# A two-path decoder layer on eight cores: four blocks loaded ahead of the role branch, and gamma and beta spread by four products instead of transfers

## The chip, the cores and the metric

The kernel runs on the 8 cores of one Trainium2 chip. There is no exchange between cores. The metric is the device time in microseconds (us) of the slowest core, less is better.

## What is computed

One layer (DEPTH = 1, D = 2048) on a prompt of 512 rows and on 8 decode sequences of 8 rows each. All data is fp32.

```
proj = x @ w_in                     -> u_a, gate_a (1024 each), u_b, gate_b, m_a, m_b (2048 each)
y_a  = ((windowed means of u_a, 4 groups, minus u_a) @ pool_w) * pool_scale * silu(gate_a)
xc   = causal 4-tap convolution of u_b + conv_b
r, i = sigmoid(xc @ lru_wa + lru_ba), sigmoid(xc @ lru_wx + lru_bx)    (16 blocks of 128 channels)
a    = exp(-8 r softplus(-lru_L));   h_t = a_t h_(t-1) + sqrt(1 - a_t^2) i_t xc_t
y_b  = h * silu(gate_b)
merged = sigmoid(m_a + b0) * (y_a @ w_proj_a) + sigmoid(m_b + b1) * (y_b @ w_proj_b)
y = layernorm(2^0.25 x + merged @ w_out) * ln_g + ln_b
```

The outputs are y for both batches and the last rows of u_a, u_b and h as the new states. ln_g is the gamma and ln_b the beta of the code.

## The kernel before, in words

**Roles.** Each core owns 64 rows of the prompt. Cores 0 to 6 have the role "long": the recurrence over h needs all rows before, so each takes a window of 512 rows (448 of history and its own 64) through u_b, convolution, gates and scan, and does the rest for its own 64 rows. Core 7 has the role "short": the first 64 rows of the prompt and the 64 decode rows, with no history. Both programs are in one kernel. Every engine loads a word `role` and branches (`by_role`, L1337): the long program follows the comparison directly, the short one stands behind it and is jumped to. What stands ahead of the branch is done by all cores: SP issues the load of `role` and of the first u_b block (L1347, L1350), PE does six warm-up products of zeros.

**Blocks.** All weights stream through a ring of places in the buffer `raw`, 128 partitions x 1024 floats (512 KB) each, by transfers that SP issues in the order of `plan.blocks`. `Plan` writes out that order and PE's order of steps by hand-made rules: for each of 16 tiles of u_b (128 channels) eight ticks, between them "row" blocks of the other matrices (gate_b, u_a, gate_a, m_a, proj_a, m_b, proj_b) that need only the core's own rows, and at the end the blocks of proj_b with h = 6, 7 and the 32 "pair" blocks of w_out. A u_b tile has two blocks (`UB_PARTS`). Long cores also load x as 8 blocks (x0 to x7), one for each tick of the first tile. `ranks` gives each block a place: four places for u_b, 16 for rows and x on a long core (14 on the short one), and once u_b is done, `tail_raw` places more in memory that x had (12 and 3). SP waits with `block_used` until the block that was in the place has been used.

**Splitting.** For fp32 precision at the fast rate, u_b and x on long cores are split by ACT into a rounded part `hi` (L770) and by DVE into the rest `lo` (L928), and PE does three products (L611 to L613); the short core does so for row blocks (L661 to L663). The other products are plain fp32 (L674), which the trace records as two passes each. On a long core each row block's two products go to the two halves of the output partitions, so they run at the same time.

**The own rows of x.** Long cores: POOL copies them out of the x blocks to `x_own` (L1275). The short core: SP loads `x_own` in four transfers (L532) right after the branch and ahead of the second u_b block.

**The end on a long core.** The last tile's gates (L623 to L625), its recurrence on DVE and ACT, then the last proj_b blocks, the turning of the merged rows (L737), the pair blocks, and the norm: statistics on DVE (L1072, L1183), a product with `fold` that adds the two halves (L750), and for each of two halves of 512 columns two DVE operations, (z - mean) * gamma and then * rstd + beta (L1196, L1197). `z` is 128 x 1024: partitions 0 to 63 hold columns 0 to 511 and 1024 to 1535 of y, partitions 64 to 127 the others. Gamma and beta must so stand in each of 64 partitions. POOL loads them with four transfers of 64 x 1024 floats that read one row for 64 partitions (`norm_load`, L1245 to L1248): gamma to `bias` after the first part of proj_b 0, beta after the last proj_b row of panel 0, just behind `fold`. The short core loads gamma and beta in its own way (L1300), which stays.

Of the kernel before, what the change touches and what calls it, by code (L numbers as in the profile page):

```python
# [52 lines left out]
UB_RAW, UB_HI, AHEAD = 4, 2, 6  # L53

# [9 lines left out]
BANK_UB, BANK_R, BANK_I, BANK_ROW, BANK_TURN = (0, 1), 2, 3, (4, 5), (6, 7)  # L64

# [46 lines left out]
class Plan:  # L112
# [3 lines left out]
    def __init__(self, r):  # L116
# [104 lines left out]
    def row(self):  # L221
# [24 lines left out]
    def ranks(self):  # L246
# [20 lines left out]
        ub, rows = list(range(UB_RAW)), list(range(UB_RAW, self.r.ring))  # L267
        raw, before = self.places(("u_b", "row", "x"), {"u_b": ub, "row": rows, "x": rows})
# [13 lines left out]
        self.raw, self.raw_before, streamed, self.raw_count = raw, before, {}, {}  # L282
# [97 lines left out]
ROLES = (LONG, SHORT)  # L380


def inputs_of(r):
# [3 lines left out]
    if not r.older:  # L387
        s |= {"x_own": (P, DT, r.xo)}
    else:
        s |= {"x": (X_PARTS, P, X_K * r.u)}  # L390
    if r.halves:
        s |= {"norm": (2, 2, 1, PW), "fold": (P, P)}
# [19 lines left out]
def allocate(nc, ctx, r, raw):  # L412

    b = {"raw": raw}
    b["lo"] = put(nc, ctx, r.name, "lo", [P, r.ring, HALF], F32R)
    b["hi"] = put(nc, ctx, r.name, "hi", [P, (0 if r.raw_ub else UB_HI) + r.row_hi, HALF], F32R)
# [34 lines left out]
    if r.samples:  # L451
# [4 lines left out]
           [("tail_raw", [P, r.tail_raw, HALF]), ("m_s", [P, DT, r.tok]), *([("beta", [P, PW]), ("fold", [P, P]), ("off", [P, 1])] if r.halves else [("z", [P, D])]),  # L456
            ("stats", [P, PANELS, 6]), ("moments", [P, 2]), ("var", [P, 1]), ("dev", [P, 1]), ("rstd", [P, 1]), ("shift", [P, 1])])
# [13 lines left out]
    "role_landed warm_zero warm table_loaded x_own_landed0 x_own_landed1 x_own_landed2 x_own_landed3 "  # L471
# [6 lines left out]
    "rest_step out_step z_stats eps_ready moments_ready moments_folded fold_landed var_ready dev_ready shift_ready scaled pool_scaled normed last_normed "  # L478
# [39 lines left out]
def x_own_landed(s):  # L518
    return s.x_own_landed0, s.x_own_landed1, s.x_own_landed2, s.x_own_landed3


FIRST_STREAMED = 1
# [5 lines left out]
def sync_program(sp, nc, r, b, plan, s, io, landed):  # L528

    def x_own(part):  # L530
# [964 lines left out]
```

## Time and profile before

| | us |
|---|---|
| runs (3): median | 457.75 |
| the profiled execution's own time | 457.95 |
| its span on core 3, the slowest | 456.1 |
| shortest span (core 2) | 450.9 |
| PE busy on core 3 | 422.5 (93%) |
| DVE, ACT, POOL busy on core 3 | 243.4, 180.6, 32.7 |

The page is of core 3. PE is the matrix engine, PEld its weight loads, DVE, ACT and POOL the others; SPq, ACTq and POOLq are queues that issue transfers. In rows of windows the columns are the stretch, its length, busy us and number of records of PE, PEld, DVE, ACT and POOL, then the granted PE clock as a share of full, the mean busy share of the 16 DMA engines and the GB/s that they moved. In rows of a timeline the bracket at the end is the idle time before and what ended it. The chain of waits is followed back from the last instruction; "issue" in it is time for which the profile shows no wait. L numbers are lines of the kernel before.

### The profile page before, as it was taken

To read this page: it belongs to the slowest core of one execution; us is meant where nothing else is said; L and a number is where in the kernel's file an instruction comes from. 1 tells how busy PE (TensorE), PEld (TensorE's weight loads), DVE (VectorE), ACT (ScalarE), POOL (GpSimd) and SP (SyncE) were. 2 spreads that over 40 slices of the span, in tenths; PEclk is the share of its full clock that TensorE was granted. 3 is DMA by queue.
4 is the path that set the end of the run, shared out by engine and by line. 5 is a ranking of instruction groups with operands and counts; after the bars stand their busy time and mean duration, and the time that the engine had idled before them with its cause. 6 is when DMAs were issued, how large, how long until landed. Compare 5 with 4: busy or idle time off the path is not lost.

```text
span 456.1 us, 5247 instructions; the slowest of 8 cores (450.9 to 456.1 us)
## 1 busy us (share of the span) xinstructions
PE 422.5 (93%) x1862; PEld 235.5 (52%) x1862; DVE 243.4 (53%) x363; ACT 180.6 (40%) x241; POOL 32.7 (7%) x69
## 2 busy tenths in 40 slices
PE   6689999999999999999999999999999998699960
PEld 2447465385747475656564747474838383123210
DVE  2547645545374747473748474747464845652113
ACT  3433362343544461516553626364444444320000
POOL 1220101010000000010101010100000100110000
PEclk9898999999999999999999999999999999979995
DMA  6999999997999999889998999999999899999942
GB/s 193 329 341 343 306 347 322 329 319 215 294 304 322 306 283 300 286 284 306 341 336 298 308 298 299 330 332 305 338 284 341 263 349 325 346 306 336 331 187 52
DMA packets 40259, 137.26 MB, mean 301 GB/s; under 512 B 4835, under 2 KB 7043, under 8 KB 40098
## 3 DMA queue, kind: packets, MB, share of 16 engines
q1 hardware_dynamic: 36946, 131.56, 88.7%
q10 hardware_dynamic: 2688, 3.56, 2.4%
q0 software_dynamic: 592, 1.73, 1.4%
q8 instruction: 17, 0.28, 0.3%
q14 instruction: 16, 0.13, 0.1%
HBM read 136.21 MB, written 0.62 MB: 300 GB/s over the span
## 4 chain that ended last, share of the span: by engine, by line
PE 81%; DMA 8%; DVE 4%; SPq 2%; ACT 2%; issue 2%; DVEq 0%; ACTq 0%
PE ps L674 34%; PE ps L611 13%; PE ps L613 12%; PE ps L612 12%; DMA sb_all_raw<-ub_w 4%; DMA sb_long_tail_raw<-row_w 4%; PE ps L623 2%; PE ps L625 2%; PE ps L624 2%; PE ps L686 2%; SPq L552 1%; PE ps L737 1%; PE ps L697 1%; DVE sb_long_val L1102 1%; SPq L560 1%
## 5 line engine op out<-in xcount | busy, mean ns | idle before, releaser
L674 PE MATMUL ps<-sb_all_raw,sb_long_x_own 128*64 128x512 f32 x512 | 115.0, 596 | 0.0
L611 PE MATMUL ps<-sb_long_x_s,sb_long_hi 128*128 128x512 f32 x256 | 104.3, 408 | 9.2 <-DVE sb_long_x_s L928 6.4
L613 PE MATMUL ps<-sb_long_x_s,sb_long_lo 128*128 128x512 f32 x256 | 102.6, 401 | 0.0
L612 PE MATMUL ps<-sb_long_x_s,sb_long_hi 128*128 128x512 f32 x256 | 102.4, 400 | 0.0
L674 PEld LDWEIGHTS ps<-sb_all_raw,sb_long_x_own 128*64 128x64 f32 x512 | 36.7, 137 | 68.3 <-issue 67.8
L611 PEld LDWEIGHTS ps<-sb_long_x_s,sb_long_hi 128*128 128x128 f32 x256 | 48.9, 191 | 34.2 <-issue 8.9
L613 PEld LDWEIGHTS ps<-sb_long_x_s,sb_long_lo 128*128 128x128 f32 x256 | 48.8, 191 | 11.8
L612 PEld LDWEIGHTS ps<-sb_long_x_s,sb_long_hi 128*128 128x128 f32 x256 | 48.9, 191 | 11.1
L928 DVE TENSOR_TENSOR sb_long_lo<-sb_all_raw,sb_long_hi 128x1024 fp32r<-128x1024 f32 x32 | 39.1, 1222 | 24.1 <-ACT sb_long_hi L770 24.1
L993 DVE SCALAR_TENSOR_TENSOR sb_long_gx<-sb_long_i_tanh,sb_long_conv_x 128x512 f32<-128x512 f32 x16 | 11.1, 693 | 56.3 <-ACT sb_long_i_tanh L812 56.3
L770 ACT ACTIVATE sb_long_hi<-sb_all_raw 128x1024 fp32r<-128x1024 f32 x32 | 33.4, 1046 | 9.6 <-DMA sb_all_raw<-ub_w 4.9
L977 DVE SCALAR_TENSOR_TENSOR sb_long_conv_x<-sb_long_conv_ext,sb_long_params,sb_long_conv_x 128x512 f32<-128x512 f32 x48 | 35.9, 748 | 1.4
L1215 POOL TENSOR_TENSOR sb_long_small_lo<-sb_long_small_raw,sb_long_small_hi 128x256 fp32r<-128x256 f32 x16 | 14.7, 920 | 281.2 <-ACT sb_long_small_hi L786 281.2
L811 ACT ACTIVATE sb_long_r_tanh<-ps,sb_long_bias_ri 128x512 f32<-128x512 f32 x16 | 11.0, 690 | 57.5 <-PE ps L625 52.9
L794 ACT ACTIVATE sb_long_conv_ext<-ps 128x512 f32<-128x512 f32 x16 | 9.6, 599 | 53.1 <-PE ps L613 48.6
L804 ACT ACTIVATE sb_long_conv_x_hi<-sb_long_conv_x 128x512 fp32r<-128x512 f32 x16 | 10.1, 630 | 50.4 <-DVE sb_long_conv_x L977 50.4
L674 PE MATMUL ps<-sb_all_raw,sb_long_yb_s 128*64 128x512 f32 x104 | 24.0, 613 | 4.3 <-DVE sb_long_val L1102 4.3
L836 ACT ACTIVATE sb_long_low<-ps 64x512 f32<-64x512 f32 x18 | 10.7, 594 | 33.2 <-PE ps L674 32.7
L1102 DVE TENSOR_TENSOR sb_long_val<-ps,sb_long_low 64x512 f32<-64x512 f32 x18 | 12.2, 680 | 20.8 <-ACT sb_long_low L836 20.7
L1004 DVE SCALAR_TENSOR_TENSOR sb_long_root<-sb_long_decay,sb_long_root 128x512 f32<-128x512 f32 x16 | 11.1, 693 | 18.9 <-ACT sb_long_root L824 18.8
L824 ACT ACT_TABLE_LOAD x16 | 20.5, 1283 | 0.3
L1033 DVE TENSOR_TENSOR_SCAN sb_long_root<-sb_long_decay,sb_long_gx 128x512 f32<-128x512 f32 x16 | 19.6, 1224 | 0.5
(111 smaller groups left out, 407.4 us busy)
## 6 DMA issues: line engine op xcount, KB each, us to landing
sb_all_raw<-row_w SPq DMA_DIRECT2D x190, 512.0 KB, 13.3
sb_all_raw<-ub_w SPq DMA_DIRECT2D x32, 512.0 KB, 11.3
sb_long_tail_raw<-row_w SPq DMA_DIRECT2D x18, 512.0 KB, 18.2
sb_all_raw<-long_x SPq DMA_DIRECT2D x8, 512.0 KB, 10.8
sb_long_small_raw<-lru_w ACTq DMA_DIRECT2D x15, 128.0 KB, 6.5
sb_long_pool_w<-pool_w ACTq DMA_DIRECT2D x1, 1024.0 KB, 14.7
sb_long_bias<-b_merge SPq DMA_DIRECT2D x8, 128.0 KB, 7.6
sb_long_silu_a<-long_x_rows POOLq DMA_DIRECT2D x1, 512.0 KB, 6.2
```

The costliest lines, as they stand in the source:

```text
L611: pe.matmul(out, hi, b.x_s[:, k, 0:r.u], start=k == 0, stop=False)
L612: pe.matmul(out, hi, b.x_s[:, k, r.u:], start=False, stop=False)
L613: ins = pe.matmul(out, lo, b.x_s[:, k, 0:r.u], start=False, stop=k == DT - 1)
L674: ins = pe.matmul(out, x, w, start=begin, stop=end)
L770: act.activation(dst, src, ACT.Copy).then_inc(s.hi_ready, 1)
L824: act.activation(b.root[:, :], b.half[:, :], ACT.Sqrt, scale=0.25).then_inc(s.root_ready, 1)
L928: dve.tensor_tensor(dst, src, f32(hi), ALU.subtract).then_inc(s.dve_lo, 1)
L977: ins = dve.scalar_tensor_tensor(out=b.conv_x[:, :], in0=b.conv_ext[:, k:k + X], scalar=col(CONV_W + k * DT), in1=b.conv_x[:, :], op0=ALU. ...
L993: dve.scalar_tensor_tensor(out=b.gx[:, :], in0=b.i_tanh[:, :], scalar=1.0, in1=b.conv_x[:, :], op0=ALU.add, op1=ALU.mult).then_inc(s.gated, 1)
L1033: dve.tensor_tensor_scan(b.root[:, :], b.decay[:, :], b.gx[:, :], 0.0, ALU.mult, ALU.add).then_inc(s.h_ready, 1)
L1102: dve.tensor_tensor(b.val[0:tok, u % 2, :], src, b.low[0:tok, :], ALU.add).then_inc(s.row_val, 1)
L1215: pool.tensor_tensor(b.small_lo[:, :], b.small_raw[:, :], f32(b.small_hi[:, :]), ALU.subtract).then_inc(s.small_lo, 1)
```

## The change

**Ahead of the branch** SP now issues four blocks, not one: u_b block 0, two blocks of x (`x_head`) to the last two places of the ring (18 and 19), and u_b block 1. On long cores these are x0 and x1; the first tile's order of blocks becomes u_b 0, x0, x1, u_b 1, x2 to x7, and the ring's places for rows and x are turned so that x0 and x1 fall on 18 and 19. On the short core, whose ring has 18 places, they are all of its x, 128 rows x 2048, and `x_own` is a view of places 18 and 19 for good; its four transfers and their semaphores are gone.

**Gamma and beta on long cores.** `norm_load` and its four transfers are gone. One transfer of 8 partitions x 1024 floats, issued by ACT at the end of the first tile, brings the 4 + 4 panels of 512 and a selecting matrix of ones and zeros into `bias[0:8]`. A new PE step `norm` ahead of the first proj_b block with h = 6 makes four fp32 products of it (8 partitions deep, 128 output partitions, 512 columns) into PSUM banks 0 to 3; DVE reads gamma and beta from there.

The diff, cut to its core:

```diff
+HEAD_X = 2
...
+BANK_GAMMA, BANK_BETA = (0, 1), (2, 3)
+NORM_ROWS = 2 * PANELS
...
-                if t % (UB_TICKS // UB_PARTS) == 0:
+                if n == 0 and t == 0:
+                    self.block(("u_b", 0, 0))
+                    for part in range(HEAD_X if r.older else 0):
+                        self.block(("x", part))
+                    self.block(("u_b", 0, 1))
+                elif n and t % (UB_TICKS // UB_PARTS) == 0:
                     self.block(("u_b", n, t * UB_PARTS // UB_TICKS))
-                if n == 0 and r.older:
+                if n == 0 and r.older and t >= HEAD_X:
                     self.block(("x", t))
                 self.step(("u_b", n, t))
...
+            if self.r.halves and self.units[u] == PROJ_B_LAST[0] and h == PROJ_B[1][0]:
+                self.step(("norm",))
...
+        if self.r.older:
+            rows = rows[-HEAD_X:] + rows[:-HEAD_X]
...
-        self.raw, self.raw_before, streamed, self.raw_count = raw, before, {}, {}
+        streamed = {} if self.r.older else {HEAD_PLACE + i: 1 for i in range(HEAD_X)}
+        self.raw, self.raw_before, self.raw_count = raw, before, {}
...
+HEAD_PLACE = max(r.ring for r in ROLES) - HEAD_X
...
+    if not r.older:
+        put(nc, ctx, r.name, "x_head", [P, HEAD_X, HALF])
+        b["x_own"] = raw[:, HEAD_PLACE:HEAD_PLACE + HEAD_X, :].rearrange("p a (k n) -> p (a k) n", n=r.xo)
...
-        b["gamma"] = b["bias"][:, :, :].rearrange("p a n -> p (a n)")
+        b["beta"] = b["gamma"] = b["z"]
...
-    def x_own(part):
-        k = own_tiles(part)
-        sp.dma_start(b.x_own[:, k, :], io[r.name + "_x_own"][:, k, :]).then_inc(x_own_landed(s)[part], 16)
...
-        if not r.older and block == ("u_b", 0, 1):
-            for part in range(OWN_PARTS):
-                x_own(part)
...
+    def norm():
+
+        pe.wait_ge(s.norm_landed, 16)
+        pe.wait_ge(s.ub_copied, DT)
+        pe.wait_ge(s.i_ready, DT)
+        for i, bank in enumerate(BANK_GAMMA + BANK_BETA):
+            ins = pe.matmul(ps[:, bank, :], b.bias[0:NORM_ROWS, 1, i * P:(i + 1) * P], b.bias[0:NORM_ROWS, 0, :], start=True, stop=True)
+        ins.then_inc(s.norm_spread, 1)
+        return ins
...
+            if r.halves:
+                act.dma_start(b.bias[0:NORM_ROWS, :, :].rearrange("p a n -> p (a n)"), io[r.name + "_norm"]).then_inc(s.norm_landed, 16)
...
-        dve.wait_ge(s.norm_landed, 64)
+        dve.wait_ge(s.norm_spread, 1)
         for q in range(PANELS // 2):
             cols = slice(q * PANEL, (q + 1) * PANEL)
             z = b.z[:, cols]
-            then(dve.scalar_tensor_tensor(out=z, in0=z, scalar=b.shift[:, 0:1], in1=b.gamma[:, cols], op0=ALU.subtract, op1=ALU.mult), s.rest_step)
-            dve.scalar_tensor_tensor(out=z, in0=z, scalar=b.rstd[:, 0:1], in1=b.beta[:, cols], op0=ALU.mult, op1=ALU.add).then_inc(s.normed, 1)
+            then(dve.scalar_tensor_tensor(out=z, in0=z, scalar=b.shift[:, 0:1], in1=ps[:, BANK_GAMMA[q], :], op0=ALU.subtract, op1=ALU.mult), s.rest_step)
+            dve.scalar_tensor_tensor(out=z, in0=z, scalar=b.rstd[:, 0:1], in1=ps[:, BANK_BETA[q], :], op0=ALU.mult, op1=ALU.add).then_inc(s.normed, 1)
...
-    def norm_load(to, which):
-
-        for a, lanes in enumerate((slice(0, OWN), slice(OWN, P))):
-            pool.dma_start(to[lanes, :], io[r.name + "_norm"][which, a].partition_broadcast(OWN)).then_inc(s.norm_landed, 16)
...
-            if i == plan.at["end", plan.at["unit", "proj_b", 0, 0]]:
-                pool.wait_ge(s.row_val, plan.at["unit", "m_b", PANELS - 1, 0] + 1)
-                norm_load(b.gamma, 0)
...
-                norm_load(b.beta, 1)
...
-            for j in range(FIRST_STREAMED):
-                place = plans[0].raw[j]
-                sp.dma_start(raw[:, place, :], io["ub_w"][j]).then_inc(landed[place], 16)
+            sp.dma_start(raw[:, 0, :], io["ub_w"][0]).then_inc(landed[0], 16)
+            for i in range(HEAD_X):
+                sp.dma_start(raw[:, HEAD_PLACE + i, :], io["x_head"][i]).then_inc(landed[HEAD_PLACE + i], 16)
+            sp.dma_start(raw[:, 1, :], io["ub_w"][1]).then_inc(landed[1], 16)
             by_role(sp, sync_program, io, landed)
...
+            norm = np.zeros((NORM_ROWS, 2 * PANEL), f)
+            norm[:, :PANEL] = np.concatenate([a["ln_g"], a["ln_b"]]).reshape(NORM_ROWS, PANEL)
+            for lane in range(NORM_ROWS):
+                norm[lane, PANEL + lane * OWN:PANEL + (lane + 1) * OWN] = 1
+            mine |= {"norm": norm, "fold": np.tile(np.eye(OWN, dtype=f) / 2, (2, 2))}
```

SP, the first transfers, on a long core (`role_sb` is the role word; `ub_w` are u_b blocks, `long_x` blocks of x). Before:

```order
L1347 DMA role_sb<-role 1x1
L1350 DMA sb_all_raw<-ub_w 128x1024
L1339 TENSOR_LOAD role_sb [waits role_landed]
L1339 ISA x2
L1340 COMPARE_AND_BRANCH
L552 DMA sb_all_raw<-long_x 128x1024 x3
L554 DMA sb_long_params<-params 128x136
L555 DMA sb_long_small_raw<-lru_w 128x256
L556 DMA sb_long_keep<-long_keep 128x8
L552 DMA sb_all_raw<-long_x 128x1024
L558 DMA sb_all_raw<-ub_w 128x1024
```

and now:

```order
L1358 DMA role_sb<-role 1x1
L1359 DMA sb_all_raw<-ub_w 128x1024
L1361 DMA sb_all_raw<-x_head 128x1024 x2
L1362 DMA sb_all_raw<-ub_w 128x1024
L1350 TENSOR_LOAD role_sb [waits role_landed]
L1350 ISA x2
L1351 COMPARE_AND_BRANCH
L560 DMA sb_all_raw<-long_x 128x1024
L562 DMA sb_long_params<-params 128x136
L563 DMA sb_long_small_raw<-lru_w 128x256
L564 DMA sb_long_keep<-long_keep 128x8
L560 DMA sb_all_raw<-long_x 128x1024 x5
```

x0, x1 and the second u_b block have moved ahead of the load of the role and of the comparison; the second u_b block, which was behind x3, is now ahead of x2.

SP, the first transfers of the short program, behind the branch. Before:

```order
L1340 UNCONDITIONAL_BRANCH [waits rows_stored,pool_stored,y_stored]
L532 DMA sb_short_x_own<-short_x_own 128x512 x4
L558 DMA sb_all_raw<-ub_w 128x1024
L560 DMA sb_all_raw<-row_w 128x1024 x3
L558 DMA sb_all_raw<-ub_w 128x1024
L560 DMA sb_all_raw<-row_w 128x1024 x6
L558 DMA sb_all_raw<-ub_w 128x1024
```

and now:

```order
L1351 UNCONDITIONAL_BRANCH [waits rows_stored,pool_stored,y_stored]
L568 DMA sb_all_raw<-row_w 128x1024 x3
L566 DMA sb_all_raw<-ub_w 128x1024
L568 DMA sb_all_raw<-row_w 128x1024 x6
L566 DMA sb_all_raw<-ub_w 128x1024
L568 DMA sb_all_raw<-row_w 128x1024 x2
```

The four transfers of x_own and the second u_b block are gone from here, and row blocks are the first thing that SP issues.

PE on a long core, around the first proj_b block with h = 6 (two products for each block; `landed` is the arrival of a place's block, `yb_ready` the y_b tiles, `row_val` DVE's sum of an earlier unit). Before:

```order
L674 MATMUL ps<-sb_all_raw,sb_long_yb_s 64x512 [waits landed18,yb_ready]
L674 MATMUL ps<-sb_all_raw,sb_long_yb_s 64x512
L674 MATMUL ps<-sb_all_raw,sb_long_yb_s 64x512 [waits landed19,yb_ready]
L674 MATMUL ps<-sb_all_raw,sb_long_yb_s 64x512
L674 MATMUL ps<-sb_all_raw,sb_long_yb_s 64x512 [waits landed4,yb_ready,row_val]
L674 MATMUL ps<-sb_all_raw,sb_long_yb_s 64x512
L674 MATMUL ps<-sb_all_raw,sb_long_yb_s 64x512 [waits landed5,yb_ready,row_val]
```

and now:

```order
L682 MATMUL ps<-sb_all_raw,sb_long_yb_s 64x512 [waits landed16,yb_ready]
L682 MATMUL ps<-sb_all_raw,sb_long_yb_s 64x512
L682 MATMUL ps<-sb_all_raw,sb_long_yb_s 64x512 [waits landed17,yb_ready]
L682 MATMUL ps<-sb_all_raw,sb_long_yb_s 64x512
L704 MATMUL ps<-sb_long_bias 128x512 [waits i_ready,ub_copied,norm_landed]
L704 MATMUL ps<-sb_long_bias 128x512 x3
L682 MATMUL ps<-sb_all_raw,sb_long_yb_s 64x512 [waits landed18,yb_ready,row_val]
L682 MATMUL ps<-sb_all_raw,sb_long_yb_s 64x512
L682 MATMUL ps<-sb_all_raw,sb_long_yb_s 64x512 [waits landed19,yb_ready,row_val]
```

The four new products stand between the last block of proj_b 3's first part and the first h = 6 block. The blocks' places are turned by two (16 where 18 was), their order is the same.

## Rows read from the trace of the kernel before

**Rows 1.** Spans and granted clock of the cores.

```profile
core 3: 456.1 us, clock 0.973
...
core 7: 455.6 us, clock 0.964
```

**Rows 2.** Core 3, busy tenths in 40 equal slices (the page).

```profile
PE   6689999999999999999999999999999998699960
...
DMA  6999999997999999889998999999999899999942
```

**Rows 3.** Core 3, the chain that ended last: start us, us, what.

```profile
13.48 18.21 DMA sb_all_raw<-ub_w
...
386.75 0.68 ACT sb_long_i_tanh L812
...
413.81 11.14 PE ps L674 x51
424.94 17.25 DMA sb_long_tail_raw<-row_w
442.33 1.09 PE ps L674 x4
```

**Rows 4.** Core 3, windows up to 32 us: engines, then PEclk, DMA share, GB/s.

```profile
3.00:4.00 1.00, 1.00 (x2) 0.34 (x1) 0.09 (x2) 0.00 (x0) 0.00 (x0) 1.00 0.94 336
4.00:6.00 2.00, 2.00 (x5) 0.91 (x4) 0.00 (x0) 0.65 (x1) 0.00 (x0) 1.00 0.70 162
...
12.00:32.00 20.00, 16.25 (x63) 10.34 (x61) 9.91 (x11) 8.84 (x11) 5.54 (x8) 0.93 1.01 338
```

**Rows 5.** Core 3, windows from 356 us on, same columns.

```profile
356.00:360.00 4.00, 4.00 (x22) 1.29 (x18) 3.86 (x6) 1.15 (x2) 1.06 (x2) 1.00 0.64 168
359.00:371.00 12.00, 12.00 (x56) 7.02 (x51) 6.70 (x9) 5.52 (x8) 0.00 (x0) 1.00 1.01 321
376.00:396.00 20.00, 15.81 (x71) 5.61 (x69) 11.49 (x19) 8.89 (x12) 0.43 (x2) 1.00 1.01 331
398.00:412.00 14.00, 12.96 (x49) 3.69 (x49) 8.50 (x14) 3.15 (x6) 2.45 (x5) 0.78 1.02 321
412.00:428.00 16.00, 16.00 (x82) 5.58 (x80) 1.00 (x2) 0.77 (x2) 0.00 (x0) 1.00 0.99 324
```

**Rows 6.** Core 7, timeline, SP's first transfers: start us, us.

```profile
1.15 0.37 SPq L1350 DMA_DIRECT2D sb_all_raw<-ub_w  x1
...
7.50 4.63 SPq L532 DMA_DIRECT2D sb_short_x_own<-short_x_own  x4
```

**Rows 7.** Core 3, timeline, SP's first x blocks.

```profile
2.93 1.28 SPq L552 DMA_DIRECT2D sb_all_raw<-long_x  x3
```

**Rows 8.** Core 7, windows after the branch, columns as in Rows 4.

```profile
4.00:10.00 6.00, 5.43 (x10) 1.96 (x8) 0.06 (x1) 0.00 (x0) 1.85 (x4) 1.00 0.25 56
10.00:20.00 10.00, 3.82 (x16) 3.29 (x16) 1.39 (x2) 1.26 (x2) 0.47 (x1) 0.67 0.93 201
```

**Rows 9.** Core 7, the chain that ended last: start us, us, what.

```profile
2.87 4.63 issue
...
265.52 20.17 DMA sb_all_raw<-row_w
```

**Rows 10.** Core 3, line L1248, the norm transfers: issue ns, first and last start.

```profile
L1248 POOL DMA_DIRECT2D sb_long_bias<-long_norm x2: 523/537/551, 357.5 to 358.0; - x2
L1248 POOL DMA_DIRECT2D sb_long_beta<-long_norm x2: 512/518/525, 398.3 to 398.8; - x2
...
DMA to landing us min/median/max: 8.1/9.2/10.4
```

**Rows 11.** Core 3, timeline, PE: warm-up products; the wait before 398 us.

```profile
1.47 7.03 PE L1360 MATMUL ps<-sb_all_raw 128*128 128x512 f32 x12 [1.47 <-DVE sb_all_raw L1373]
...
398.33 1.98 PE L674 MATMUL ps<-sb_all_raw,sb_long_yb_s 128*64 128x512 f32 x4 [4.33 <-DVE sb_long_val L1102]
```

**Rows 12.** Core 3, timeline, DVE: an operand in PSUM, and none.

```profile
443.45 0.69 DVE L1071 SCALAR_TENSOR_TENSOR sb_long_silu_a<-sb_long_silu_a,ps 128x512 f32<-128x512 f32 x1 [10.31 <-PE ps L674]
...
446.82 0.75 DVE L1196 SCALAR_TENSOR_TENSOR sb_long_silu_a<-sb_long_silu_a,sb_long_shift,sb_long_bias 128x512 f32<-128x512 f32 x1
```

More of the change, by code:

```diff
@@ L386, in inputs_of @@
          "keep": (P, r.starts), "mean": (P, 2 * GROUPS, r.tok) if r.halves else (r.xo, GROUPS, r.tok)}
[L387 to L390, printed above, removed]
+    if r.older:
+        s |= {"x": (X_PARTS - HEAD_X, P, X_K * r.u)}
     if r.halves:
-        s |= {"norm": (2, 2, 1, PW), "fold": (P, P)}
+        s |= {"norm": (NORM_ROWS, 2 * PANEL), "fold": (P, P)}
     if r.samples:
@@ L470 @@
 SEMAPHORES = (
[L471 removed]
+    "role_landed warm_zero warm table_loaded "
     "small_landed params_landed ident_landed pool_landed states_landed keep_landed bias_landed rows_landed norm_landed "
@@ L515, in own_tiles, with x_own_landed @@
     return slice(part * DT // OWN_PARTS, (part + 1) * DT // OWN_PARTS)
-def x_own_landed(s):
-    return s.x_own_landed0, s.x_own_landed1, s.x_own_landed2, s.x_own_landed3
-FIRST_STREAMED = 1
+def x_own_landed(landed, part):
+    return landed[HEAD_PLACE + part * HEAD_X // OWN_PARTS]
 WARM_SLOT = UB_RAW + 11
@@ L551, in sync_program @@
         if kind == "x":
-            sp.dma_start(raw, io[r.name + "_x"][which[0]]).then_inc(landed[plan.raw[j]], 16)
+            sp.dma_start(raw, io[r.name + "_x"][which[0] - HEAD_X]).then_inc(landed[plan.raw[j]], 16)
             if which[0] == HEAD_LOADS:
@@ L594, in u_b @@
             if n == 0:
-                pe.wait_ge(x_own_landed(s)[t * OWN_PARTS // UB_TICKS], 16)
+                pe.wait_ge(x_own_landed(landed, t * OWN_PARTS // UB_TICKS), 16)
             if n >= 2 and t == 0:
@@ L738, in turn @@
         ins.then_inc(s.turn_done, 1)
-    do = {"u_b": u_b, "gates": gates, "row": row, "look": look, "mix": mix, "turn": turn}
+    do = {"u_b": u_b, "gates": gates, "row": row, "look": look, "norm": norm, "mix": mix, "turn": turn}
     for i, (what, *which) in enumerate(plan.steps):
@@ L773, in x_own @@
         k = own_tiles(part)
-        act.wait_ge(x_own_landed(s)[part], 16)
+        act.wait_ge(x_own_landed(landed, part), 16)
         act.activation(b.x_s[:, k, 0:r.xo], b.x_own[:, k, :], ACT.Copy).then_inc(s.x_hi, 1)
@@ L1458 @@
         mine = {"x_rows": two_high(rows) if r.halves else rows, "mean": mean, "keep": np.broadcast_to(keep, (P, r.starts))}
+        x = x.reshape(P, -1, HALF).transpose(1, 0, 2)
         if r.older:
-            mine |= {"x": x.reshape(P, X_PARTS, -1).transpose(1, 0, 2)}
-        else:
-            mine |= {"x_own": x}
+            mine |= {"x": x[HEAD_X:]}
         if r.halves:
-            mine |= {"norm": np.stack([two_high(a[n].reshape(1, D)).reshape(2, 1, PW) for n in ("ln_g", "ln_b")]), "fold": np.tile(np.eye(OWN, dtype=f) / 2, (2, 2))}
+            norm = np.zeros((NORM_ROWS, 2 * PANEL), f)
[3 more added lines that the diff above has]
+            mine |= {"norm": norm, "fold": np.tile(np.eye(OWN, dtype=f) / 2, (2, 2))}
         if r.samples:
@@ L1468 @@
         own |= {f"{r.name}_{n}": np.ascontiguousarray(v) for n, v in mine.items()}
-        in_maps.append(shared | own | {"role": np.array([[ROLES.index(r)]], np.int32)})
+        in_maps.append(shared | own | {"x_head": np.ascontiguousarray(x[:HEAD_X]), "role": np.array([[ROLES.index(r)]], np.int32)})
     nc = bacc.Bacc("TRN2", target_bir_lowering=False, num_devices=1, dynamic_dma_scratch_size=4096)
```

8 lines of the change are left out of this document (4 added, 4 removed).

## The prediction

> **What bounds the kernel now.** I read the spans of the cores first. The time is that of the slowest core. That is core 3 at 456.1 us, and core 7 is next to it at 455.6 [rows 1]. Cores 0 to 6 run the long program and core 7 the short one, so a gain counts only if both programs get it. The profiled execution took 457.95 us, 1.85 us more than the longest span; the median of the runs is 457.75, so both are the same to 0.2 us.
>
> The page's slices of core 3 come next [rows 2]. PE and the DMA share both read 9 nearly everywhere, so shares alone don't tell which one limits. The chain of waits of core 3 does, at its two ends [rows 3]. At the front, the u_b block of the second tile is issued at 13.48 us and lands at 31.7; PE waits for it and for its split. The stream of blocks is served in order, and its DMA share is 1.0 with 338 GB/s from 12 to 32 us [rows 4], so the front is limited by bytes. In the middle, PE works without a break. At the end the last weight block is issued at 424.94, lands 17.25 us later, and the last four product records follow at 442.33. 17 us is a backlog: at 324 GB/s [rows 5] a block of 524 KB takes 1.62 us, so some ten blocks stand ahead. The share is 1.0 in every stretch from 359 us on [rows 5]. So the end of a long core is set by how many bytes its queues still move after 359 us, and by when that stretch begins.
>
> PE's own floor there: 112 of the 128 records of the last product stage remain at 413.81 (16 came before), at 11.14/51 = 0.218 us each 24.5 us, so 438.3. It ends at 443.4 now. The slack between stream and PE is 5.1 us.
>
> Core 7 is another case. Its SP issues the first block at 1.15 us and, after the branch, x_own only at 7.50 [rows 6]. Core 3's SP issues x0 at 2.93 [rows 7]. From 4 to 10 us core 7's queues move 56 GB/s [rows 8]. Its chain calls 4.63 us of the pause "issue", a wait for nothing that the profile shows, and goes later through five long waits for row_w blocks, the last of them up to 285.7 us [rows 9], then through PE. A core that waits for its stream so often carries an earlier stream on to the end.
>
> **Part 1: four blocks ahead of the branch.** Long cores: the same transfers in nearly the same order; x0, x1 and u_b part 1 are issued from about 1.5 us, where SP now waits for the role (x0 at 2.93) [rows 7]. u_b part 1 moves from sixth to fourth place, so x2 and x3 come one block later in the order and x4 to x7 keep theirs. PE's last stall for x ends at x4, and the next one at the second tile's u_b block: both have the same bytes ahead of them as before. So the gain is the hole in the stream: 336 GB/s in 3 to 4 us, 162 in 4 to 6 [rows 4], so (336 - 162) x 2 = 348 KB, which at 336 GB/s is 1.0 us. Ends: 0, if the low rate is the start of a transfer and no hole, and 1.4 us, the whole time between the end of SP's first issue (1.52) and x0 (2.93). I take 1.0. ACT and DVE split u_b part 1 ahead of x2 now, in the order of landing: nothing waits behind it that has landed.
>
> Core 7: three more blocks, 1.57 MB, are queued before the branch. Between 4 and 10 us only 6 x 56 = 336 KB were moved, where 6 x 336 = 2.0 MB could be, so all three fit. They are 1.57 MB / 336 = 4.7 us of stream; SP's three issues of some 0.4 us each stand ahead of its branch and take a little from it. I take 4.5 us; ends 2.5 (a slower branch under load) and 6.0 (SP's whole pause, 1.52 to 7.50). Core 7: 455.6 - 4.5 = 451.1.
>
> The other engines on core 7 take the same branch. They don't set the end, since the stream does.
>
> **Part 2: gamma and beta.** Removed are four transfers of 262 KB on POOL's queue, issued at 357.5 and 398.3 us and landing 8 to 10 us later [rows 10]: 1.05 MB, nearly all within the stretch in which the end is a matter of bytes. At 324 GB/s that is 3.2 us. Lower end: gamma fell partly into the one gap of the stream (356 to 360 us, share 0.64) [rows 5]; if it filled only that, 1.6 us for beta stay. Upper end: the two stretches in which they fly move 321 GB/s where 331 are moved between them [rows 5]; (331 - 321) x 26 us = 260 KB or 0.8 us more, so 4.0. Added are 32 KB on ACT's queue near 28 us, 0.1 us of stream in a place where PE is about to wait: 0.1, inside the rounding.
>
> Added on PE are four products 128x128 by 128x512 of fp32. The warm-up products have this shape: 12 records take 7.03 us, 0.59 each [rows 11], and the records of the last stage, which run two at a time, 2 x 0.218 = 0.44 each. So 8 records are 3.5 us, and 4.7 at the worst. They wait for the landed rows, the last u_b copy and the last i_tanh (387.4 in the chain [rows 3]) and stand ahead of the first proj_b block with h = 6, which runs near 393. Behind them PE is idle for 4.33 us now, until 398.33, for DVE's row_val [rows 11]. The wait hides them: cost 0. If they ran without cover, 3.5 us would meet the slack that is left between stream and PE (end 439.2 against 437.3, so 1.9 us) and cost 1.6. After this idle time the granted clock is 0.78 over 398 to 412 us, where it is 1.00 from 376 to 396 [rows 5]: part of it runs at 1.2 GHz. With the hole filled the clock may stay up, which makes PE up to 14 x 0.22 = 3 us earlier and the end no earlier, since the stream ends last.
>
> DVE's four last operations read gamma and beta from PSUM. L1196 takes 0.75 us from SBUF, and L1071, with one operand in PSUM, 0.69 [rows 12]. I take 0; ends 4 x 0.06 = 0.25 us either way. POOL loses four issues of 0.5 us, which nothing waits for.
>
> **Sum.** Core 3: 456.1 - 1.0 - 3.2 = 451.9. Its stream then ends 4.2 us earlier and PE's floor 1.0 earlier, so the stream still ends last. Core 7: 451.1. The slowest core is at 451.9, the time 451.9 + 1.85 = 453.7 us, 0.9% below the profiled 457.95.
>
> **A rule weighed.** SP's pause of 4.63 us on core 7 and of nothing like it on core 3 [rows 6, 7, 9] shows the price of going to the second program. The Trainium skill (Runtime: NRT & Kernel Launch, Instruction fetch mechanics) says that a taken branch to a place outside the buffered pages makes the engine fetch the target by DMA before it goes on. By this rule the trace agrees, and the change puts 1.5 MB in the queues just ahead of that fetch. The Trainium skill (DMA: Bandwidth & Descriptors, Queues, rings and completion order) also says that each DMA engine takes turns between its queues by packets, so the fetch would not stand behind whole blocks, and the sum stays. No row shows a branch taken under a full queue; the third rival below prices it from rows.
>
> **Rivals.**
> - The tail gives nothing. If the last block came late because its place was freed late (SP issues it at 424.94 behind a wait for block_used) and not for the bytes ahead, core 3 keeps its tail: 456.1 - 1.0 = 455.1, time 456.9. Against it: share 1.0 and 17.25 us to landing. Partly true would be 455.
> - Core 7 gains little, as its early part is held by other things (ACT's params, POOL's histories in short packets). With 1 us it ends at 454.6, time 456.4. For it: from 10 to 20 us it moved 201 GB/s at share 0.93 [rows 8], and part of these packets stays. Against it: the long waits for row_w.
> - Slower than before: the branch on core 7 under load. Its stream of rows starts its data near 18 us now (x_own and u_b part 1, 1.57 MB, at 56 and then 201 GB/s). After the change it starts two us behind SP's return. The return costs nothing until 16 us, against 7.50 now; from there each us is one more. Even a branch that waited for all four blocks (2.1 MB from 3 us at 336 GB/s, until 9.3) and then took its 4.6 us would return at 14. A return at 20 us gives core 7 455.6 + 4 = 459.6, time 461.4.
> - More than the sum: both upper ends, capped by PE's slack: 1.4 + 4.0 gives core 3 450.7; with core 7 at 6.0 the time is 452.5, and 451 with luck in the spread between cores.
>
> **How the numbers follow.** Forecast 0.60 (its own range 452.0 to 455.3), tail gives little 0.15, core 7 gives little 0.12, more than the sum 0.08, slower than before 0.05. The range reaches to the first two rivals and to the fourth: 451.0 to 457.3. A measurement of this kernel can tell about 2% from no change; that is below 448.6 or above 466.9. The first needs more than every upper end here (0.03, out of the fourth case), the second a return of the branch past 25 us (0.02, out of the slower case); within 2% 0.95.
>
> **What would show it.** On core 3: no hole at 4 to 6 us; u_b part 1 landed before x2; the second tile's u_b block landed near 30.7; eight records of the new products between 392 and 397 us with little idle before the next; clock above 0.78 over 398 to 412; last product's end near 439. On core 7: x_head and both u_b parts landed by 10 us and the waits for row_w some 4 us earlier. It is wrong if the last block still lands 17 us after its issue near 425 on core 3, if core 7 is the slowest, or if its first transfer behind the branch is issued after 12 us.

## The result and the profile after

The changed kernel takes 454.47 us (median of 20 runs), the kernel before 458.52 on the same chip (20 runs). The ratio is 0.9913, 95% interval 0.9894 to 0.9932: 0.9% faster, within the 2% to which the prediction gave 0.95, and 0.8 us from the predicted 453.7. The execution in the profile took 452.35 us; its slowest core is now core 2 with 450.5 us, core 3 has 448.9 and core 7 449.3. The ratios, here and below, leave out executions in which a die ran at a lower clock and took longer, and a core's span from several executions takes only those in which its own mean clock was 0.95 or more; on the chip of runs 5 to 8 that leaves hardly any long core but core 6.

Both ends of core 3 moved. First the windows of core 3 after the change (columns as in [rows 4, 5]):

```profile
4.00:6.00 2.00, 2.00 (x4) 0.78 (x3) 0.52 (x1) 1.06 (x1) 0.00 (x0) 1.00 1.08 219
...
12.00:32.00 20.00, 13.86 (x57) 7.92 (x55) 9.19 (x11) 8.70 (x11) 6.04 (x8) 1.00 0.98 324
...
376.00:396.00 20.00, 17.81 (x66) 6.50 (x62) 10.79 (x18) 8.28 (x11) 0.00 (x0) 0.91 1.01 337
396.00:400.00 4.00, 4.00 (x11) 1.12 (x12) 2.61 (x5) 0.00 (x0) 1.89 (x4) 0.57 1.03 350
398.00:412.00 14.00, 12.61 (x61) 3.90 (x58) 8.62 (x14) 3.53 (x7) 0.37 (x1) 0.94 1.00 323
412.00:428.00 16.00, 16.00 (x78) 5.47 (x78) 0.00 (x0) 0.38 (x1) 0.00 (x0) 1.00 1.00 334
```

The hole at 4 to 6 us is closed: the share is 1.08, not 0.70 [rows 4]. But the rate in it is 219 GB/s, where 162 were moved before and the prediction counted on 336. From 376 us on the stream's share is 1.0 as before [rows 5]. The chain that ended last on core 3 shows both ends:

```profile
13.38 17.27 DMA sb_all_raw<-ub_w
...
392.62 3.63 PE ps L704 x8
396.25 4.45 PE ps L682 x12
...
412.24 24.21 PE ps L682 x112
```

The u_b block of the second tile lands at 13.38 + 17.27 = 30.65 us, 1.0 earlier than before [rows 3]. The eight records of the new products take 3.63 us from 392.62 on, where PE waited 4.33 us [rows 11]. And the last stage's 112 records run in one piece: PE waits for no block any more and is done at 436.45 us, 7.0 earlier. Core 3 is now bound by PE, which the prediction did not expect. So are cores 5 and 6. Core 2, the slowest, is still bound by its last block, as cores 0, 1 and 4 are. Its chain:

```profile
412.98 7.07 PE ps L682 x33
420.05 16.99 DMA sb_long_tail_raw<-row_w
437.18 1.09 PE ps L682 x4
```

SP's first transfers on core 7, then its pause in the chain:

```profile
1.57 0.89 SPq L1361 DMA_DIRECT2D sb_all_raw<-x_head  x2
2.50 0.43 SPq L1362 DMA_DIRECT2D sb_all_raw<-ub_w  x1
11.59 1.49 SPq L568 DMA_DIRECT2D sb_all_raw<-row_w  x3
```

```profile
3.87 7.72 issue
```

The first transfer behind the branch is issued at 11.59 us, 4.1 later than before [rows 6], and the pause is 7.72 us, not 4.63 [rows 9]. The stretch in between is full, while the next one profits less:

```profile
4.00:10.00 6.00, 4.57 (x10) 1.67 (x8) 0.00 (x0) 0.00 (x0) 1.42 (x3) 1.00 0.97 244
10.00:20.00 10.00, 4.71 (x23) 4.66 (x24) 2.56 (x5) 3.24 (x5) 1.10 (x3) 0.59 0.96 257
```

From 4 to 10 us there are 244 GB/s where 56 were, from 10 to 20 257 against 201 [rows 8]. DVE's four last operations take the same time with gamma and beta in PSUM (groups by line; mean ns of one behind the comma):

```profile
L1217 DVE SCALAR_TENSOR_TENSOR sb_long_silu_a<-sb_long_silu_a,sb_long_rstd,ps 128x512 f32<-128x512 f32 x2 | 1.5, 748 | 0.1
L1216 DVE SCALAR_TENSOR_TENSOR sb_long_silu_a<-sb_long_silu_a,sb_long_shift,ps 128x512 f32<-128x512 f32 x2 | 1.5, 744 | 0.0
```

0.748 and 0.744 us each; 0.75 before [rows 12].

### The profile page after: what moved, and what is told of

Its sections match the earlier page's. It is cut to its first block, busy times and chain, and to the rows that moved or that the text cites. A ratio compares the mean times of both kernels' runs of the same rounds, so it can differ in the third digit from the quotient of the medians.

```text
span 450.5 us, 5261 instructions; the slowest of 8 cores (446.7 to 450.5 us)
## 1 busy us (share of the span) xinstructions
PE 422.4 (94%) x1870; PEld 235.2 (52%) x1870; DVE 243.5 (54%) x363; ACT 180.3 (40%) x241; POOL 32.3 (7%) x65
## 4 chain that ended last, share of the span: by engine, by line
PE 79%; DMA 12%; SPq 3%; DVE 3%; ACT 1%; issue 1%; DVEq 0%; ACTq 0%
PE ps L682 34%; PE ps L619 12%; PE ps L621 12%; PE ps L620 12%; DMA sb_all_raw<-ub_w 6%; DMA sb_long_tail_raw<-row_w 4%; DMA sb_all_raw<-long_x 3%; PE ps L631 2%; PE ps L632 2%; PE ps L633 2%; SPq L568 2%; PE ps L694 1%; PE ps L755 1%; PE ps L704 1%; PE ps L715 1%
## 5 line engine op out<-in xcount | busy, mean ns | idle before, releaser
L619 PEld LDWEIGHTS ps<-sb_long_x_s,sb_long_hi 128*128 128x128 f32 x256 | 48.3, 189 | 36.3 <-issue 8.9
L620 PEld LDWEIGHTS ps<-sb_long_x_s,sb_long_hi 128*128 128x128 f32 x256 | 48.4, 189 | 10.8
```

What stands on the lines that cost most here:

```text
L619: pe.matmul(out, hi, b.x_s[:, k, 0:r.u], start=k == 0, stop=False)
L620: pe.matmul(out, hi, b.x_s[:, k, r.u:], start=False, stop=False)
```

## The experiments

Twelve runs were made, four on each of three chips, each beside the kernel before on its own chip; some repeat a kernel on another chip. "Cores 0 to 5" is the median over the executions of the mean span of these six long cores; the 95% intervals of differences of spans, in brackets, come from drawing the executions anew. Each profile is of one execution. All edits are shown against the changed kernel.

**Does each part act where the prediction put it?** Run 1 is the changed kernel.

> The changed kernel once more, to stand beside the three that follow. Both theories: the slowest core at 450 to 452 us, the time 452.5 to 454.5, ratio to before 0.991; core 7's first transfer behind the branch near 11.6 us; core 3's PE ends near 437 us; core 7 near 449.

Measured: ratio 0.9924 (0.9884 to 0.9964). Cores 0 to 5: 452.4 us against 457.0 before, so -4.6 (-5.1 to -3.9). Core 7: 457.4 against 459.2, so -1.8 (-3.6 to 2.0), and not the 449 expected; it is the slowest core in 6 of the 7 executions that the ratio uses, and in these it has 456.7 against 459.3. This chip takes 3 to 4 us more with either kernel. Core 7's queues are full from 28 to 280 us in every profile (share 0.99 to 1.00), and in that time they move 334 to 335 GB/s on the chip of the first profiles and 323 to 328 on this one and that of runs 9 to 12.

Run 2 keeps the head and takes gamma and beta by transfer again:

```diff
-                self.step(("norm",))
...
+                norm_load(b.gamma, 0)
...
+                norm_load(b.beta, 1)
```

> The four blocks stay ahead of the branch; gamma and beta come by four transfers again. Theory A (the two parts act on different cores: the head on core 7 and a little on the long ones, gamma and beta on the long ones alone, by their bytes): core 7 near 449.5, the long cores 1 us below before, core 3 at 455, so the time is 456.5 to 457.5 and the ratio 0.997 to 1.000; the last block's landing is back on core 3's chain. Rival B (the head alone does nearly all of it, and the long cores' 7 us came from an earlier stream): long cores at 450 to 452, time 453 to 454, ratio 0.991.

Measured: ratio 0.9988 (0.9952 to 1.0024). Cores 0 to 5: -0.7 (-1.3 to -0.1). So rival B falls: the head alone gives the long cores little. Core 7 has 457.5, only 1.7 (-1.8 to 3.6) below the kernel before, where theory A wanted some 6.

Run 3 has the head of the kernel before, and the products:

```diff
-            sp.dma_start(raw[:, 1, :], io["ub_w"][1]).then_inc(landed[1], 16)
...
+        if not r.older and block == ("u_b", 0, 1):
+            for part in range(OWN_PARTS):
+                x_own(part)
```

> Gamma and beta by four products, the head as before. Theory A: long cores at 449 to 452, core 7 unchanged at 455 to 456 and the slowest, time 456.5 to 457.5, ratio 0.997 to 1.000. Rival B: long cores 1 us below before at most, 455, and core 7 at 455.6. Either gives nearly the same time; the spans of cores 0 to 6 tell them apart.

Measured: ratio 0.9981 (0.9943 to 1.0019). Cores 0 to 5: -4.3 (-4.8 to -3.5); core 7: 459.8, the slowest in all 11 runs. Theory A holds for the long cores: the norm part moves them and is hidden in the time, since core 7 stands above them. Neither part alone moves the time by what can be told; both together do.

Run 4 asks what in the norm part gives the 4.3 us. It is the changed kernel, and POOL moves the same bytes at the two old places to buffers that nothing computes with:

```diff
+    def spare_load(to, first):
+
+        for a, lanes in enumerate((slice(first, OWN), slice(OWN, P))):
+            pool.dma_start(to[lanes, :], io[r.name + "_norm"][a:a + 1, :].partition_broadcast(lanes.stop - lanes.start)).then_inc(s.spare_landed, 16)
```

> The changed kernel, and four transfers of the same bytes (less 8 partitions of 128 in one) by POOL at the two old places, to a buffer that nothing computes with; DVE waits for them where it waited for gamma and beta. The products stay. Theory A (bytes in the full stream are what the norm part gives back): the long cores lose 3 to 6 us again, core 3 at 453 to 455, its last block's landing on the chain, core 7 unchanged near 449, time 455.5 to 457, ratio 0.996. Rival C (the gain comes from PE: the hole filled and the clock kept up, the bytes are hidden): long cores stay at 449 to 451 and the time at 453 to 454.

Measured: ratio 0.9993 (0.996 to 1.0025). Cores 0 to 5: 456.4, which is 4.0 (3.2 to 4.5) above run 1 and 0.1 (-0.5 to 0.8) from run 2, which has no products at all. The last block is at the end of core 3's chain again, as in [rows 3]:

```profile
414.81 11.43 PE ps L682 x53
426.24 17.37 DMA sb_long_tail_raw<-row_w
443.75 1.09 PE ps L682 x4
```

So putting the transfers back takes away nearly all that the norm part gave, and the products beside them make no difference that can be told. Rival C is out. At 4.0 to 4.3 us (runs 4 and 3) for 1.05 MB the transfers cost more than the 3.2 us that their bytes take at 324 GB/s. While they fly, the queues move less in all: from 358 to 362 us, as a mean of cores 0 to 6, 264 GB/s in the kernel before, 265 in run 2 and 266 in run 4, against 322 in the profiled changed kernel, 292 in runs 1 and 3 and 306 in run 9, with a mean share of 0.98 to 1.03 in all but run 3 (0.92). Why the rate falls isn't settled.

**The pause of core 7's SP.** Run 5 has one block ahead of the branch, run 6 three (it moves only the last line of these):

```diff
-            for i in range(HEAD_X):
-                sp.dma_start(raw[:, HEAD_PLACE + i, :], io["x_head"][i]).then_inc(landed[HEAD_PLACE + i], 16)
-            sp.dma_start(raw[:, 1, :], io["ub_w"][1]).then_inc(landed[1], 16)
             by_role(sp, sync_program, io, landed)
```

> The changed kernel, but SP issues only u_b block 0 ahead of its branch; the two blocks of x and u_b part 1 are the first that it issues behind it, in the same order and places. Theory A (the pause of core 7's SP is the fetch of the second program, and it is longer the more the stream moves): core 7's SP comes back near 7.5 us or earlier, as before the change, and its first row_w block is issued about a us later; core 7 is 2 to 5 us longer than with four ahead; the long cores lose 0.7 to 1.0 us. Rival D (the pause has a length of its own, 7.7 us, or comes from the places and sizes of the blocks): SP comes back at 11 to 12 again.

> The changed kernel, but u_b part 1 is issued as the first transfer behind the branch, so three blocks (1.57 MB) stand ahead of it. Theory A: SP comes back between 8.5 and 11 us, about 1 us earlier than with four; what is gained there is lost by the block that waits, and core 7 is within 1 us of the changed kernel. If each fetch stood behind all blocks already queued, it would be 1.6 us earlier per block (one block 7.5, three 10, four 11.6); if only the share of the engines mattered, three and four would be nearly the same (11 to 11.6).

Run 8 turns SP's two programs round, so that core 7 falls through and the long cores jump:

```diff
-            with engine.If(role == 0):
-                program(engine, nc, LONG, buffers[0], plans[0], s, *more)
+            with engine.If(role == first):
+                program(engine, nc, ROLES[first], buffers[first], plans[first], s, *more)
...
-            by_role(sp, sync_program, io, landed)
+            by_role(sp, sync_program, io, landed, first=1)
```

> The changed kernel, but in SP's code the short program stands first and the long one behind the branch that is taken. Theory A (the pause is the price of the jump to the second program): core 7's SP issues its next transfer at 3 to 4 us and core 7 is 1 to 4 us shorter; the long cores' SP comes back at 11 to 12 us instead of 3.9, with its queue empty from about 9, so 2 to 3 us of their stream are lost and they end 1 to 3 us later; the time is 0 to 2 us above the changed kernel. Rival F (core 7's pause belongs to its load, the histories and parameters, not to the jump): core 7 as before this edit, the long cores too.

SP's first transfer behind the branch (timelines): core 7 in run 5,

```profile
7.33 0.82 SPq L546 DMA_DIRECT2D sb_all_raw<-x_head  x2
```

core 7 in run 6,

```profile
10.54 0.35 SPq L566 DMA_DIRECT2D sb_all_raw<-ub_w  x1
```

core 7 in run 8,

```profile
4.14 1.94 SPq L568 DMA_DIRECT2D sb_all_raw<-row_w  x3
```

and core 3 in run 8:

```profile
11.06 0.35 SPq L560 DMA_DIRECT2D sb_all_raw<-long_x  x1
```

The pause goes with the jump, not with the core or its load: rival F is out. So is D, since with one block ahead SP is back at 7.33 us. In the chains it is 3.4 to 3.5 us (runs 3 and 11) or 4.46 (runs 5 and 10) with one block ahead, 7.14 with three, 7.34 to 7.95 with four (runs 1, 2, 4, 7 and 9). The second and third block together add 2.7 us or more, the fourth 0.2 to 0.8, where moving it takes 1.6. Neither simple picture in the expectation of run 6 fits: traffic slows the fetch, but it doesn't stand behind all that is queued.

Core 7's spans on this chip: 455.2 before, 451.2 with one block, 453.6 with three, 449.7 with four (run 7, below), 449.3 with the short program first; 7 to 11 executions each, and those of one kernel spread over 8 to 10 us. Only with four ahead (-5.5, -8.3 to -0.1) and with the short program first (-5.9, -12.0 to -1.9) does the interval exclude no change. Core 6, a long core, has 448.7 in run 8 and 446.9 in runs 5 and 6: 1.9 more (0.0 to 3.4), within the 1 to 3 expected. Core 7 was expected 1 to 4 shorter than with four ahead of its jump, and 0.4 is what came.

As run 5 seemed to have most of core 7's gain with its pause unfilled, runs 9 to 11 asked on a third chip whether x in two transfers, not in four, was the cause (theory G). Run 9 is the changed kernel, run 10 is run 5 again, and run 11 is run 10 with the short core's x in four:

```diff
+        for cols in [slice(0, HALF)] if r.older else [slice(0, HALF // 2), slice(HALF // 2, HALF)]:
+            sp.dma_start(b.raw[:, HEAD_PLACE + i, cols], io["x_head"][i][:, cols]).then_inc(landed[HEAD_PLACE + i], 16)
```

> The changed kernel, to stand beside the three that follow. Core 7's SP back at 11.5 to 11.8 us; core 7's span 4 to 6 us below that of the kernel before, the long cores' 5 below. Where the other runs of the changed kernel stand: ratio 0.991.

> Only u_b block 0 ahead of the branch, x in two transfers behind it. Theory G (most of core 7's gain comes from x in two transfers to the ring, not from what stands ahead of the branch): core 7 is 1 to 2 us above the changed kernel and 3 to 4 below the kernel before, and the long cores 0.5 to 1 above the changed kernel. Theory A (most of it comes from the filled pause): core 7 is 3 to 5 us above the changed kernel and 0 to 2 below the kernel before.

> As the run before, and the short core's x comes in four transfers of 262 KB with rows of 2 KB, as in the kernel before, not in two with rows of 4 KB. Theory G, if the number or form of the transfers does it: core 7 goes back to the kernel before (3 to 4 us longer than with two transfers), its u_b part 1 is issued near 12 us and not at 8.2, with SP's four issues of x 2.5 to 4.6 us long. If it is neither: core 7 as with two transfers, within 1 us. The long cores are the same in both.

Measured, core 7: 459.1 before, 458.1 in run 9 (-1.0, -3.9 to 1.1, where 4 to 6 were expected), 458.6 in run 10, 460.2 in run 11. Run 10 less run 9 is 0.5 (-2.0 to 3.4), run 11 less run 10 is 1.6 (-0.6 to 3.9): inconclusive, and neither G nor A gets the size that it asked for. The ratios are 0.9953 (0.9922 to 0.9984), 0.998 (0.9954 to 1.0007) and 0.9979 (0.995 to 1.0007). On the long cores runs 9 and 10 differ by 0.1 (-0.3 to 0.7): the filled hole is worth next to nothing at their end. The norm part alone, run 10 against the kernel before, gives them 3.7 (3.4 to 4.1).

Run 12 is run 8 on this chip.

> The short program first in SP's code. From its look on another chip: core 7's SP goes on at 4.1 us and core 7 is 0.5 to 3 us below the changed kernel; the long cores' SP comes back near 11, and they are 1 to 3 us above the changed kernel. Time within 2 us of the changed kernel, above it if the long cores set the end and below it if core 7 does. If the long cores had no use for the early stream (PE sets their end), they stay and the time falls by up to 1.5 us.

Measured: ratio 0.995 (0.9926 to 0.9974), as run 9. Core 7: 457.8, from run 9 -0.3 (-5.0 to 3.0). The long cores: 0.4 (-0.5 to 1.3) above run 9. That is less than the 1 to 3 expected, and the reason is at the end of the program (below). Core 7 from 10 to 20 us in run 3 (head as before),

```profile
10.00:20.00 10.00, 3.58 (x16) 2.97 (x16) 2.08 (x3) 1.90 (x3) 0.00 (x0) 0.63 1.01 245
```

in run 9 (the changed kernel),

```profile
10.00:20.00 10.00, 2.90 (x16) 2.85 (x17) 2.56 (x5) 2.19 (x4) 2.32 (x4) 0.69 0.83 201
```

and in run 12:

```profile
10.00:20.00 10.00, 3.76 (x17) 3.70 (x18) 1.49 (x4) 2.09 (x4) 2.32 (x4) 0.58 1.01 368
```

With four blocks ahead of a jump the share falls to 0.83 and the rate to 201 GB/s after 10 us, since SP is back only at 11.5: the hole is filled at 4 to 10 us and another opened behind it. Summed over the windows up to 28 us, core 7 moves 6.2 MB in run 3, 6.1 to 6.6 in runs 1, 2, 4 and 9, and 7.8 in run 12. On the chip of the first profiles it was 5.7 before and 7.3 after: there the head did give core 7 bytes, and at 280 us the lead was still there (89.9 and 91.7 MB). One thing that differs is when the other engines come back from their jumps: on core 7, ACT's first transfer is issued at 7.31 us and POOL's at 8.58 in that profile, at 9.54 to 10.51 and 10.00 to 11.72 in runs 1, 2, 4 and 9.

Core 3 of run 12 moved 7.1 MB by 32 us and that of run 9 9.2, and yet the ends of the long cores differ by 0.4 us. The 2.1 MB, 6 us of stream, are not made up on the way: by 280 us core 3 has moved 83.4 and 86.2 MB. The middle of core 3, in run 12,

```profile
100.00:160.00 60.00, 60.00 (x282) 38.02 (x282) 32.45 (x48) 27.97 (x38) 4.78 (x10) 1.00 0.88 291
160.00:220.00 60.00, 60.00 (x274) 36.11 (x271) 35.18 (x54) 24.68 (x34) 3.34 (x7) 1.00 0.92 294
```

and in run 9:

```profile
100.00:160.00 60.00, 60.00 (x284) 35.10 (x283) 33.65 (x49) 27.02 (x36) 3.83 (x9) 1.00 0.95 303
160.00:220.00 60.00, 60.00 (x271) 38.76 (x271) 34.48 (x55) 25.66 (x36) 4.30 (x9) 1.00 0.95 290
```

PE is busy 60 us of 60 in both, and the DMA share is below 1 (0.88 and 0.92, 0.95 and 0.95): here the stream waits for places that PE frees, and a PE that began late stays late. The last operation of core 3 in run 9 (span 453.4) and in run 12 (span 456.0), from the chains:

```profile
445.98 0.75 DVE sb_long_silu_a L1217
```

```profile
450.85 0.75 DVE sb_long_silu_a L1217
```

The last operation of core 7 in run 9 and in run 12 (span 458.7 in both):

```profile
454.15 0.75 DVE sb_short_z L1228
```

```profile
451.65 0.75 DVE sb_short_z L1228
```

So the work of core 3 ends 4.9 us later in run 12, that of cores 0 to 5 on average 2.2 us later (449.2 and 447.0), and that of core 7 2.5 us earlier. What hides this is the stretch from the last operation to the end of the span. It is 5.8 to 6.9 us on the long cores and 3.1 to 3.8 on core 7 in every profile with the long program first in SP's code, but 4.2 to 5.3 on the long cores and 5.6 and 6.3 on core 7 in runs 8 and 12. Run 12 thus moves some 2 us at the end of the program from the long cores to core 7. The likely reason is that the program that stands first must jump over the other when it is done; no run isolates that. A late stream does cost the long cores something, then: about half of what it is late by 32 us (1.4 MB or 4.4 us, mean of cores 0 to 5). Core 7 had 1.3 MB more by 28 us in run 12 than in run 9, but with spans that spread over 9 us one profile of each can't show that its work ended earlier for that.

**The cover of the products.** Run 7 moves them to the head of the last unit, where PE has no idle time:

```diff
-            if self.r.halves and self.units[u] == PROJ_B_LAST[0] and h == PROJ_B[1][0]:
+            if self.r.halves and self.units[u] == LONG_LAST[-1] and h == 0:
```

> The four products stand ahead of the first block of the last unit (where PE never waits) and not ahead of the first proj_b block with h = 6. The step of the prediction that they are hidden (cost 0): PE's idle time of some 4 us near 394 us comes back, the products take 1.8 us at full clock or up to 3.5 further on. On cores where PE ends last (as core 3 in the profile after the change) the end is 1.8 to 3.5 us later; on cores whose last block ends them it stays. Time 0.5 to 2 us above the changed kernel. Rival E (they were not hidden, since PE lost 3.6 us at a low clock where it stood): no difference in the time or a gain.

Core 6 can be compared in all executions: 453.7 us, against 450.0 before and 446.9 with the products in the hole (runs 5 and 6). That is 6.9 more (5.1 to 7.9; 5.5 between the profiled executions), well above the 1.8 to 3.5 expected, and rival E is out. The ratio to before, 1.0131 (0.9929 to 1.0332), tells nothing by itself. PE of core 6 in run 7 (timeline):

```profile
394.53 1.98 PE L682 MATMUL ps<-sb_all_raw,sb_long_yb_s 128*64 128x512 f32 x4 [4.32 <-DVE sb_long_val L1122]
...
413.53 3.69 PE L704 MATMUL ps<-sb_long_bias 8*128 8x512 f32 x8
```

Its windows:

```profile
394.00:398.00 4.00, 3.47 (x9) 1.01 (x10) 1.84 (x3) 0.00 (x0) 1.58 (x3) 0.50 1.03 358
...
412.00:430.00 18.00, 18.00 (x68) 5.86 (x66) 0.00 (x0) 0.00 (x0) 0.00 (x0) 0.91 1.00 319
```

And those of core 6 in run 5, with the products in the hole:

```profile
394.00:398.00 4.00, 3.99 (x12) 0.91 (x10) 2.59 (x5) 0.00 (x0) 1.89 (x4) 0.57 1.00 331
...
412.00:430.00 18.00, 18.00 (x86) 6.04 (x84) 1.39 (x2) 0.00 (x0) 0.00 (x0) 1.00 1.02 355
```

The wait of 4.32 us is back, and the last 112 records begin at 410 us either way (409.90 and 410.01 in the chains), so filling the hole hadn't made PE earlier. In run 5 they run through in 24.21 us. In run 7 it takes 29.7 us: 3.58 for 16 records, 3.63 for the products, 22.47 for the other 96. The 5.5 us more are 3.6 for the products and 1.9 for a clock of 0.91, where run 5 has 1.00 from 412 to 430. What lowers that clock isn't settled.

## Why the prediction came out right, and where it missed

The forecast case came about: 0.9% from two parts that act on different cores. Step by step:

- **Head, long cores, -1.0 (0 to 1.4).** The block of the second tile lands 1.0 us earlier on core 3, as worked out, but at the end the head is worth 0.7 (0.1 to 1.3) in run 2 and 0.1 (-0.3 to 0.7) between runs 9 and 10. The term was mis-sized: it let the hole fill at 336 GB/s, and it filled at 219, so 114 KB or 0.3 us and not 348 KB. By 32 us a long core has moved hardly more with the new head than with the old one: as a mean of cores 0 to 5, 9.25 MB against 9.22 in the first profiles, 9.08 in runs 1 and 2 against 8.95 in run 3, 9.06 in run 9 against 8.95 in run 10.
- **Head, core 7, -4.5 (2.5 to 6.0).** The profiled executions differ by 6.3. The medians have -1.8 (-3.6 to 2.0) and -1.0 (-3.9 to 1.1) on the chips of runs 1 and 9, and -5.5 (-8.3 to -0.1) on that of run 7. On the first two the term was mis-sized: it counted the bytes that go into 4 to 10 us, and held the branch under load costless until 16 us. The branch took some 3 us longer, and there the queues ran at 0.76 to 0.83 from 10 to 20 us, so that by 28 us the head had given core 7 0.4 MB at most (run 3 against runs 1, 2, 4 and 9), where the term counts 1.5. In the first profiles it gave 1.6 MB. Why the same head gives more on one chip than on another stays open, and with spans of one kernel that spread over 6 to 11 us no run here could settle it.
- **Gamma and beta, -3.2 (1.6 to 4.0).** Right in kind, shown by run 4; 4.3 (3.5 to 4.8) measured in run 3 and 3.7 (3.4 to 4.1) in run 10, which also orders the first blocks anew. The term was mis-sized by pricing these bytes at the stream's own rate, since the queues move less in all while gamma flies (264 to 266 GB/s from 358 to 362 us, against 292 to 322); the prediction had such a loss in its upper end alone. The lower end took the gap at 356 to 360 us [rows 5] as room for gamma; it is on core 3 of run 3 too (share 0.64), without any gamma, so gamma had not filled it.
- **The products, 3.5 us, hidden.** 3.63 us, and hidden: on core 6 the last 112 records begin at 409.90 us with them in the hole and at 410.01 without. The price without cover, 1.6, was far too low. It stood on the slack of a core that waits for its stream; core 6, which PE bounds, paid 3.6 us in full and 1.9 for the clock on top.
- **The clock may stay up behind the filled hole.** It did not just there: 0.57 from 396 to 400 us, with PE busy 4.00 of 4.00, and 0.57 on core 6 from 394 to 398 us in run 5. 398 to 412 us rose from 0.78 [rows 5] to 0.94 on core 3, but core 3 was the lowest before: the mean of the long cores rose from 0.90 to 0.94.
- **DVE from PSUM, 0.** 0.744 and 0.748 us: nothing.
- **The stream still ends last.** It missed on cores 3, 5 and 6 of the profiled execution; PE ends core 3's stage at 436.45, not at 439. It held on cores 0, 1, 2 and 4 there, and on all seven long cores of run 1.
- **Which core sets the time.** Predicted: a long core at 451.9, core 7 below it. The highest long core has 451.9 (median of 19 runs), but core 7 is the slowest in 6 of the 19. One of the signs named for a wrong prediction, core 7 as the slowest, is thus there in part. On the slower chips core 7 sets the time mostly, and caps it: the ratios 0.9924 and 0.9953 are what it leaves of 4.6 and 3.7 us (1.0 and 0.8%) on the long cores.
- **The rule weighed.** The pause went to the long cores when they were made to jump (run 8). The Trainium skill (Runtime: NRT & Kernel Launch, Instruction fetch mechanics) has the target of a taken branch fetched by DMA, and these rows agree. The Trainium skill's other rule (DMA: Bandwidth & Descriptors, Queues, rings and completion order), that each DMA engine takes turns between its queues, agrees in that the fourth block adds 0.2 to 0.8 us and not 1.6. A fetch under load still has a price, some 3 us here; the core 7 term had it at its lower end and not in the 4.5 that it took.

That 453.7 stands so near 454.47 is partly luck: gamma and beta gave 0.5 to 1.1 us more than their term, the head gave the long cores 0.3 to 0.9 less, and core 7, which the forecast put below the long cores, is the slowest in part of the executions.

## What to carry to other kernels

When two programs share a launch, find the bound of each first: a gain on seven cores shows only as far as the eighth lets it, and each part alone may measure as nothing. Look for bytes in the stretch behind the last place where the stream waits for the engine: taking them out there was worth more than their time at the stream's rate. A hole at the front is worth the rate that it really fills with (219 GB/s here), not the best one. Work queued ahead of a jump delays the jump, so count the hole that opens behind it, and put small work on PE into a wait that other things set, for on a core that PE bounds it is paid in full anywhere else. When two programs change places, compare where the work ends and not only the spans, since the end of the program may change as well.

## What the runs showed of the hardware that was not expected

- A jump to the second program paused SP for 3.4 to 4.6 us with one block of 524 KB ahead and for 7.1 to 8.0 us with three or four; the program that falls through issued its first transfer 1.4 to 1.8 us after the start of the last one ahead of the branch.
- From the last operation to the end of the span it takes 5.8 to 6.9 us on cores whose program stands first in SP's code and 3.1 to 3.8 on the core whose program is jumped to; with SP's two programs turned round it was 4.2 to 5.3 and 5.6 to 6.3.
- Four transfers that each spread a row over 64 partitions, 1.05 MB in all, cost the end of the long cores 3.7 to 4.3 us, against 3.2 at the stream's rate.
- The kernel before took 458.5 us on one chip and 461.4 to 461.7 on two others, so only runs on one chip are compared.
